# FFN width-3 convolution moved from TensorE's 64x64 products to ScalarE and VectorE taps, and down projections over eight chunks instead of four

**Trace summary.** One profiled execution on the slowest core, in us unless ns is written; L12 is line 12 of the kernel. 1 busy time (PEld: TensorE's weight loads), 2 busy tenths in 40 slices (PEclk: granted clock), 3 DMA queues, 4 the chain that ended last, 5 costly groups with the idle time before them and its releaser, 6 DMA issues.

```text
span 1419.2 us, 30160 instructions; the slowest of 8 cores (1410.6 to 1419.2 us)
## 1 busy us (share of the span) xinstructions
PE 1341.2 (95%) x10060; PEld 669.0 (47%) x10060; DVE 823.8 (58%) x1313; ACT 712.3 (50%) x1250; POOL 309.9 (22%) x817
## 2 busy tenths in 40 slices
PE   2599999999999999999998999999999999999996
PEld 1255555555544555555554444455444444444442
DVE  1177887756776253353455877878766523542347
ACT  4657777767016423323228776788721643223324
POOL 3132121113211222222221322211121122222220
PEclk9899999999999999999999999999999999999998
DMA  9778576549997352452561875544587435543544
GB/s 177 150 89 121 80 102 90 78 79 177 172 207 139 50 77 39 65 75 29 76 122 34 163 144 89 83 68 80 80 146 159 60 60 79 79 73 42 79 63 141
DMA packets 118130, 138.99 MB, mean 98 GB/s; under 512 B 28240, under 2 KB 69216, under 8 KB 117984
## 3 DMA queue, kind: packets, MB, share of 16 engines
q0 software_dynamic: 73664, 99.84, 48.4%
q1 hardware_dynamic: 44320, 37.24, 9.5%
HBM read 213.93 MB, written 12.32 MB: 159 GB/s over the span
## 4 chain that ended last, share of the span: by engine, by line
PE 88%; DMA 4%; DVE 3%; ACT 3%; issue 2%; POOL 0%; DVEq 0%; ACTq 0%; POOLq 0%
PE psb L385 38%; PE psb L644 25%; PE psb L618 5%; PE psb L439 5%; PE psb L670 4%; PE psb L562 3%; PE psb L505 3%; DMA WB<-w_ada 2%; PE psb L579 2%; PE psb L410 1%; DMA WB<-w_up 1%; ACT FT L938 1%; DVE GV L1241 1%; DVE X L1035 1%; ACT SQ L702 1%
## 5 line engine op out<-in xcount | busy, mean ns | idle before, releaser
L644 PE MATMUL psb<-H,WB 128*128 128x512 bf16 (+1 forms) x1920 | 359.2, 347 | 1.0 <-DMA WB<-w_up 0.6
L385 PE MATMUL psb<-H,WB 128*128 128x512 bf16 (+1 forms) x1896 | 358.2, 348 | 1.1 <-ACT X L892 0.5
L922 ACT ACTIVATE UPB<-psb 128x512 bf16<-128x512 f32 (+1 forms) x240 | 122.7, 531 | 361.3 <-PE psb L644 339.3
L644 PEld LDWEIGHTS psb<-H,WB 128*128 128x128 bf16 x1920 | 171.0, 98 | 185.9 <-issue 6.5
L385 PEld LDWEIGHTS psb<-H,WB 128*128 128x128 bf16 x1896 | 169.9, 98 | 181.9 <-issue 5.5
L1030 DVE SCALAR_TENSOR_TENSOR X<-psb,MOD,X 128x512 f32<-128x512 f32 x224 | 164.8, 749 | 106.4 <-PE psb L385 60.6
L1241 DVE SCALAR_TENSOR_TENSOR GV<-psb,PV,FT 128x512 bf16<-128x512 f32 (+1 forms) x120 | 71.8, 664 | 255.7 <-ACT FT L938 255.7
L385 PE MATMUL psb<-GV,WB 128*128 128x512 bf16 (+1 forms) x800 | 148.7, 347 | 0.0
L1298 POOL DMA_DIRECT2D WB<-w_in x104 | 55.9, 539 | 251.2 <-PE psb L385 119.5
L385 PEld LDWEIGHTS psb<-GV,WB 128*128 128x128 bf16 x800 | 71.8, 98 | 75.5
L702 ACT ACTIVATE SQ<-X 128x512 bf16<-128x512 f32 (+1 forms) x104 | 53.3, 548 | 87.4 <-DVE X L1030 73.0
(11 more groups left out here) (146 smaller groups left out, 1603.7 us busy)
## 6 DMA issues: line engine op xcount, KB each, us to landing
WB<-w_in POOLq DMA_DIRECT2D x104, 256.0 KB, 5.1
WB<-w_up POOLq DMA_DIRECT2D x96, 256.0 KB, 5.4
X<-xT SPq DMA_DIRECT2D x48, 256.0 KB, 5.2
WB<-w_ada POOLq DMA_DIRECT2D x48, 256.0 KB, 7.1
WB<-w_dn POOLq DMA_DIRECT2D x96, 128.0 KB, 2.9
yT<-X SPq DMA_DIRECT2D x32, 256.0 KB, 2.6
WB<-w_ro POOLq DMA_DIRECT2D x32, 160.0 KB, 4.6
UP<-US SPq DMA_DIRECT2D x64, 64.0 KB, 3.6
```

The lines of the kernel that those rows point to most:

```text
L385: ins = e.matmul(PSB[b][:, 0:ct.cn], lhsT=wt[:, k, :], rhs=rhs(k, ct), start=(k == 0), stop=(k == kc - 1))
L644: ins = e.matmul(PSB[b][:, 0:ct.cn], lhsT=wt[:, k, :], rhs=hr(k, ct), start=(k == 0), stop=(k == 7))
L922: e.activation(out=ct.halo_w(UPB, ub + GF * half + k2, 2), in_=ps(ct, "up", p, c, ct.idx), func=AF.Copy).then_inc(*up_a.up("up", p, c, ct. ...
```

**Starting point.**

- time, median of 3 (lowest to highest): 1422.09 us (1421.07 to 1424.18)
- the profiled execution's own time: 1421.06 us
- its span (slowest core; all cores 1410.6 to 1419.2): 1419.2 us
- TensorE busy: 1341.2 us, 95% of the span
- VectorE busy: 823.8 us, 58%
- ScalarE busy: 712.3 us, 50%
- GpSimd busy: 309.9 us, 22%
- TensorE's share of the chain that ended last: 88%
- mean granted TensorE clock, by core: 0.988 to 0.993

**Computes.**

```python
h = _rmsnorm(x, p["g_norm2"]) * (1 + scale2) + shift2
up = h @ p["w_up"]                                  # 1024 -> 6144 columns
up, new_ffn_buf = _causal_dwconv(ffn_buf, up, p["w_ffn_dw"], p["b_ffn_dw"])   # width 3, per channel
g, v = jnp.split(up, 2, axis=-1)
x = x + gate2 * ((jax.nn.gelu(g) * v) @ p["w_down"])   # 3072 -> 1024
```

**Modification.** The convolution leaves TensorE. ScalarE, after evicting an up tile to bf16, reads the bf16 copy back and writes the newest tap times its weight plus bias in f32 (TB), over both prompt tiles (1024 columns) in one instruction except for the first three chunks and the last. VectorE adds the two older taps with two instructions each over the same columns. Gelu then runs in place on the gate's TB, and VectorE multiplies the two TBs into GV. UPB holds four chunk pairs instead of eight, TB three. A down projection covers eight chunks (three of them instead of six), placed by `DOWNS` between the up projections of chunks; the sums of squares for the next pass move to chunks 18 to 21, and the last sweep opens four banks before it needs the last chunk.

```diff
-GF = 4
+GF = 8
 NG = 24 // GF
+NP = NG * GF
+NU, NTP, NGV = 4, 3, 12
 NK0 = 3
+NSQ = 18
+DOWNS = ((0, 0), (0, 2), (1, 1), (1, 1), (1, 1), (0, 0), (0, 0), (0, 0))
...
+        def ffn_plan():
+
+            for n in range(NP):
+                if n % GF == 0:
+                    f = 0
+                if n == 0:
+                    yield "first", 0, 0
+                elif n == NP - 1:
+                    yield "last", n, 0
+                elif n >= NK0:
+                    yield "squares", n, 0
+                    yield "up", n, 0
+                    yield "sums", n, 0
+                for _ in range(DOWNS[n % GF][0] if n >= GF else 0):
+                    yield "down", n // GF - 1, f
+                    f += 1
+                if NK0 <= n < NP - 1:
+                    yield "squares", n, 1
+                    yield "up", n, 1
+                    yield "sums", n, 1
...
+                elif n >= NK0:
+                    yield "act", n, 0
...
 TensorE
-                                for tap in range(3):
-                                    for r in range(2):
-                                        for j in range(2):
-                                            src = ct.halo_r(UPB, ub + GF * half + i - 1 + j, 2, tap)[64 * r:64 * r + 64]
-                                            ins = e.matmul(PSB[pb[r]][64 * j:64 * j + 64, 0:ct.cn], lhsT=DG3[64 * r:64 * r + 64, dk, 6 * half + 3 * j + tap, :], rhs=src, start=(tap == 0), stop=(tap == 2))
...
+                    elif what == "down":
+                        proj("dn", (p, n, i), ("w_dn", n, i), GF, gv_rhs(n), gv_ready(n), tiles, x_v)
...
 ScalarE
-                                e.activation(out=ct.tmp(FT[k]), in_=ps(ct, "cg", p, q, j, ct.idx), func=AF.Gelu_apprx_tanh, bias=pv("bfd", q * GF + j), scale=1.0).then_inc(*ffg_a.up(p, q, j, ct.idx))
...
+                def last_tap(n, half, ct):
+                    c, sl, ts = 24 * half + n, (2 * n + half) % (2 * NU), (2 * n + half) % (2 * NTP)
+                    wide = n >= NK0 and n < NP - 1
+                    if wide and ct.idx == 0:
+                        return
...
+                    elif wide:
+                        src, dst = UPB[:, sl, 2:2 + TP], TB[:, ts, 0:TP]
...
+                    e.activation(out=dst, in_=src, func=AF.Identity, bias=pv("bfd", c), scale=pv("wfd", 3 * c + 2)).then_inc(*up_a.up("tap", p, c, ct.idx))
...
+                    ins = e.activation(out=tb, in_=tb, func=AF.Gelu_apprx_tanh)
...
 VectorE
-                                e.scalar_tensor_tensor(out=ct.flat(GV, gb + j), in0=ps(ct, "cv", p, q, j, ct.idx), scalar=pv("bfd", 24 + q * GF + j), in1=ct.tmp(fa),
-                                                       op0=ALU.add, op1=ALU.mult).then_inc(*gv_v.up(p, q, j, ct.idx))
...
+                        e.scalar_tensor_tensor(out=tb, in0=at(1), scalar=pv("wfd", 3 * c + 1), in1=tb, op0=ALU.mult, op1=ALU.add).then_inc(*tick())
+                        settled()
+                        ins = e.scalar_tensor_tensor(out=tb, in0=at(0), scalar=pv("wfd", 3 * c), in1=tb, op0=ALU.mult, op1=ALU.add)
...
+                        e.tensor_tensor(out=GV[:, n % NGV, c0:c0 + cn], in0=TB[:, s0 + 1, c0:c0 + cn], in1=TB[:, s0, c0:c0 + cn], op=ALU.mult).then_inc(*gv_v.up(p, n, idx))
```

More of the change, by code:

```diff
@@ L171, in build @@
     H = alloc("H", [128, 8, NCMAX], BF16)
+    ya_at = off[0]
     YA = alloc("YA", [128, 8, NCMAX], BF16)
+    off[0] = ya_at
+    XM = alloc("XM", [128, 8, 512], F32)
+    off[0] = ya_at + 16 * NCMAX
     ST = alloc("ST", [128, NST], F32)
@@ L180, in build @@
     STAT = [alloc("STAT%d" % i, [128, 512], F32) for i in range(3)]
+    gt_at = off[0]
     GT = [alloc("GT%d" % i, [128, 512], F32) for i in range(3)]
+    off[0] = gt_at
+    FS = alloc("FS", [128, 48, NS, 2], F32)
     BT = [X[:, i, :] for i in range(8)]
@@ L292, in h_done @@
             return h_v.at(since, p, 2, 7) if ti == 2 else h_a.at(since, p, ti, ch)
[L294 to L312, removed]
+        def ffn_plan():
[17 more added lines that the diff above has]
+                    yield "sums", n, 1
+                for _ in range(DOWNS[n % GF][1] if n >= GF else 0):
+                    yield "down", n // GF - 1, f
+                    f += 1
+                if n == NK0 - 1:
+                    for k in range(NK0):
+                        yield "act", k, 1
+                        if k < 2:
+                            yield "evict", NK0, (k, 0)
+                            yield "evict", NK0, (k, 1)
+                    for k in range(NK0):
+                        yield "act", k, 2
+                    yield "evict", NK0, (0, 2)
+                    yield "evict", NK0, (1, 2)
+                elif n >= NK0:
+                    yield "act", n, 0
         def mix_plan():
@@ L333, in mix_plan, with next_squares, up_cols, gelu_cols @@
                         yield what, k
[L335 to L339, removed]
+        def next_squares(p, n, half):
+            m = 2 * (n - NSQ) + half
+            if p == NPASS - 1 or not 0 <= m < 8:
                 return []
-            return [(half, i, ct) for half in (0, 1) for ct in tiles]
+            return [(m // 4, ch) for ch in (2 * (m % 4), 2 * (m % 4) + 1)]
+        def up_cols(n, tiles):
+            if n < NK0 or n == NP - 1:
+                return [(ct.idx, ct.c0, ct.cn, (ct.idx,)) for ct in tiles]
+            return [(1, 0, TP, (0, 1))] + [(ct.idx, ct.c0, ct.cn, (ct.idx,)) for ct in tiles[2:]]
+        def gelu_cols(n, tiles):
+            if n < NK0 or n == NP - 1:
+                return [(ct.idx, ct.c0, ct.cn, (ct.idx,)) for ct in tiles]
+            return [(tiles[-1].idx, 0, tiles[-1].c0 + tiles[-1].cn, tuple(ct.idx for ct in tiles))]
         def ring_free(w, ring, n, size):
@@ L425, in sweep @@
                 lag = 2 if name == "wo" else 4
-                if name == "dn" and p < NPASS - 1:
-                    b1 = rms_open("n1", p + 1, tiles[1])
+                ahead = 4 if name == "dn" else 1
                 for rest in (False, True):
                     for f in range(8):
-                        if not rest:
+                        if not rest and f == len(got):
                             got.append(slab(refs[f], kc))
@@ L434, in sweep @@
                             ev = (name,) + key + (f, ct.idx)
[L435 to L439, removed]
+                            if rest or f >= ahead or f == 0:
+                                for g in range(ahead if not rest and f == 0 else 1):
+                                    if g > 0:
+                                        got.append(slab(refs[g], kc))
+                                    counts.bank[(name,) + key + (f + g, ct.idx)] = bank(freed, name, *key, f + g, ct.idx)
+                                    for k in range(kc - 1 if not rest and f == 0 and ahead > 1 else kc):
+                                        ready(k, ct)
+                                        ins = e.matmul(PSB[counts.bank[(name,) + key + (f + g, ct.idx)]][:, 0:ct.cn], lhsT=got[f + g][0][:, k, :], rhs=rhs(k, ct), start=(k == 0), stop=(k == kc - 1))
+                            if not rest and f < ahead and ahead > 1:
+                                ready(kc - 1, ct)
+                                ins = e.matmul(PSB[counts.bank[ev]][:, 0:ct.cn], lhsT=wt[:, kc - 1, :], rhs=rhs(kc - 1, ct), start=False, stop=True)
                             ins.then_inc(*mm.up(*ev))
[L441 to L444, removed]
                         if rest:
@@ new lines, in up_tile @@
+                def up_tile(n, half, k2, wt, m, ct):
+                    c = 24 * half + n
+                    ev = ("up", p, c, ct.idx)
+                    b = bank(up_a, *ev)
+                    counts.bank[ev] = b
+                    for k in range(8):
+                        h2_ready(k, ct)
+                        ins = e.matmul(PSB[b][:, 0:ct.cn], lhsT=wt[:, k, :], rhs=hr(k, ct), start=(k == 0), stop=(k == 7))
+                    ins.then_inc(*mm.up(*ev))
+                    mm.also("slab", m)
@@ new lines, in gv_rhs, with gv_ready @@
+                def gv_rhs(q):
+                    return lambda k, ct: ct.flat2(GV, (q * GF + k) % NGV)
+                def gv_ready(q):
+                    return lambda k, ct: w.wait_ge(*gv_v.at(p, q * GF + k, ct.idx))
+                for what, n, i in ffn_plan():
+                    if what == "first":
+                        got = {}
+                        for ct in tiles:
+                            for k2 in range(NK0):
+                                for half in (0, 1):
+                                    if ct.idx == 0:
+                                        got[k2, half] = slab(("w_up", 24 * half + k2), 8)
+                                    up_tile(k2, half, k2, *got[k2, half], ct)
+                                    if (k2, half, ct.idx) == (0, 0, 0):
+                                        rms_rest(tiles[1], "n2", p)
```

(137 more changed lines are left out.)

231 lines of the change are left out of this document (60 added, 171 removed).

**After the run.** The kernel now needs 4.0% less time.

The changed kernel takes 1366.82 us (median of 4 runs, 1362.20 to 1480.01) against 1422.65 us; the highest is a run in which the cores of one die had a lower clock, and without such runs the median is 1363.91 us, the ratio 0.9597 with a 95% interval of 0.956 to 0.9634. Timed again beside the experiments it took 1364.48 us against 1423.84, ratio 0.9589 (0.9568 to 0.961). That is about 59 us faster, where 74 had been predicted; the time lies in the stated range.

The account below looks back on a forecast made before the run. TensorE was taken to bound the kernel in the FFN, with VectorE and ScalarE about half busy. Terms: 1422 - 80 + 7 + 2 - 4 = 1347; predicted 1348 us, range 1334 to 1374.

Parts of the forecast that it names:

- The change takes 80 us off TensorE, all on the path: FFN: the convolution leaves TensorE, 74.3 us busy plus 5.6 us idle before it, all on the path setting the end.
- VectorE's tap over 1024 columns takes 1.29 us, the product 1.36, ScalarE's tap 1.24: FFN, per chunk pair: instruction times that make about 8.2 us on VectorE with gaps and about 7.5 on ScalarE.
- I allow 7 us of new waits in the first pass and 2 us in the second: FFN: TensorE waits added, 7 us before the first pass's first down, VectorE starting behind after the norm; 2 us second pass.
- The boundary between the passes gives back about 4 us: Between the two passes: squares move earlier, which should save about 4 us.
- Stretches with downs catch up: FFN stretches with down projections: a down adds 3.9 us of TensorE work per pair to 7.9, so other engines catch up.
- only regrouped: FFN down products: they stay on TensorE, merely grouped differently; no separate size given.
- The way to a slower kernel: FFN: ScalarE and VectorE wait for each other every pair, 1.8 us over 48 pairs, 86 us, about 1428; slower 0.04.

**Why the prediction was right in direction and 16 us too low.**

The forecast was 1348 us (1334 to 1374); measured were 1366.8 and, on the second occasion, 1364.5. The main cause of the gain is that the convolution leaves TensorE and PSUM altogether, 74.3 us of TensorE's time in 1440 products and the waits for banks around them; what holds it at about 59 us is that ScalarE and VectorE, which take the work over, fall behind together and make TensorE idle and then slow: 26.9 us in the two FFN stretches of core 5 by the run in which both engines had less to do. The regrouping of the down projections is the second condition of the gain: with these over four chunks again the kernel took 1403.5 us, and 20 us of gain are left.

**"The change takes 80 us off TensorE, all on the path."** The 74.3 us are gone, and the size held: with the other two engines made light (ScalarE's product and one of VectorE's taps left out) the two FFN stretches of one core shrank by 87.7 us, from 643.0 to 555.3: 74.3 us of convolution, 9.8 us of idle time and 3.6 us in which the other products were quicker. But TensorE's busy time is not the price of these products by themselves. With two thirds of the convolution's taps left out of the kernel before, TensorE had 40.0 us less convolution (34.3 instead of 74.3) and the time fell by only 12 us, where two thirds of the busy time, 49 us, had been expected; the first pass's FFN got 0.5 us shorter. There the products covered the way of twelve bank-fulls through eight banks and two other engines: 3.59 us from the first product to the next up product with three taps, 3.24 with one. The whole 80 us are to be had only because the change takes that way through PSUM out too.

**"VectorE's tap over 1024 columns takes 1.29 us, the product 1.36, ScalarE's tap 1.24."** Measured were 1281 to 1287 ns, 1358 ns and 1241 to 1244 ns. The first was scaled from rows of 512 and 128 columns of the same kind of instruction and held within 1%.

**"I allow 7 us of new waits in the first pass and 2 us in the second."** This is the step that failed, by its size: the mechanism named for it, VectorE starting behind after the norm and ScalarE's gelus waiting for it in order, is what the trace shows. Held against the kernel with both loads light, the changed one loses 22.6 us in the first pass's FFN and 4.3 in the second's, 26.9 instead of 9. With 3.7 us more saved elsewhere than forecast, these 17.9 us too little make 14.2 us on core 5 (582.2 us measured, 643 - 80 + 9 - 4 = 568 by the forecast's terms), nearly all of the 16. The one wait that the 7 us were meant for was there, where it was expected and at 7.9 us; that it came so near is partly luck, as the 7 us were an allowance and not worked out. Left out were two things. One is the clock: after that wait the granted clock stood at 0.50 for 4.6 us more, and over the two FFN stretches the same products took 8.7 us longer than in the kernel with light engines. The other is the smaller waits, which had been put down as caught up: 1.5 us for a residual addition when the first down projection begins, 1.2 us for the norm's statistics on ScalarE, 1.2 us for the last chunk's product and 3.2 us for VectorE's residual additions in the last down projection, and in the second pass 2.4 us for ScalarE's part of the norm. As to whose load it is, both count: leaving out one VectorE tap gave 13.7 us, leaving out ScalarE's product 15.5, and both 28.3. The two engines hand each chunk to and fro in fixed queues, so what one is late the other is late too: before the 7.9 us wait VectorE had stood 4.8 us for three of ScalarE's gelus, and then three of ScalarE's gelus stood 5.8 us for VectorE's taps (2.75, 1.52 and 1.52). The forecast summed each engine by itself. That their times simply add is my reading of the three sums, not shown by itself.

**"The boundary between the passes gives back about 4 us."** It did not. The squares no longer hold TensorE there (2.1 us of waits before, none now), but the eight norm instructions of VectorE (4.9 us) now stand ahead of the residual additions, and TensorE waits 3.2 us behind them, and 1.2 us for the last chunk.

**"Stretches with downs catch up."** They did, but for the waits of 1.5 and 1.2 us just named, and only because the down projections were regrouped. With down projections over four chunks the same kernel took 1403.5 us, 39 us more than the changed one: VectorE had 74.5 us more in the FFN stretches and TensorE idled 58.3 us instead of 31.9. The prediction called them "only regrouped"; for TensorE that is true, for VectorE it halves the residual additions, and two thirds of the gain hang on it.

**The way to a slower kernel**, two engines waiting for each other on every pair, appeared in small: at the first pass's start, and not on every pair.

Left open: the regrouping was not put into the kernel before by itself, so what it would be worth there, where VectorE is far from busy, is not measured. Nor was the order of the first chunks changed, which would show how much of the 7.9 us is backlog and how much is the order in which ScalarE's queue takes gelus and evictions. The clock's share was not isolated by a run of its own; 8.7 us is what the same products took longer.

**What to carry to other kernels.**

An operation's busy time on the busiest engine is its price only if nothing has to pass through banks and other engines at the same spot: look at the time from its first instruction to the next stage's first, and at what it would be with no products in between. When work moves to engines that come within some per cent of the busiest one, add up their times along one item where they hand it to and fro, look for the stage where they start behind, and price the TensorE waits with the low clock behind them: here 18.2 us more idle time came with 8.7 us more for the same products, about half as much again. Count what a regrouping does to every engine, not to the one that runs the products.

**What the runs showed of the hardware that was not expected.**

- After an idle time of 7.9 us TensorE ran at the 1.2 GHz level for about 4.6 us more before it was back at 2.4. A wait of 1.5 us later on the same core had no such stretch behind it (granted clock 1.00 in 555 to 559 us); when the same kernel was timed again, the same wait was 2.25 us, and the clock of the 8 us around and behind it was 0.84 and 0.73.
- Short breaks brought it down too, but seldom. In the kernel before with two of the three taps left out on TensorE, two breaks of 0.7 to 0.9 us stand close together at nine places of the first pass's FFN (core 5). Behind eight of them the products ran at a granted clock of 1.00, the 48 up products of a chunk pair in 7.96 us; behind one these took 9.64 us (granted clock 0.58 over 4 us). The Trainium skill describes this in "TensorE: Matmul & The Clock Gate", section "A second HAM failure mode: psum-queue depth-cycling": short breaks between groups of matmuls that cycle through banks let the clock swing; the trace agrees in that one place and not in the other eight. The other two dips of that stage each follow a wait of 2.15 us.
- ScalarE's product with scale and bias read from SBUF takes 1244 ns over 1024 columns, while gelu with neither takes 1048 ns over the same columns (core 5). By the Trainium skill ("ScalarE: Activation LUTs", section "What ACT_TABLE_LOAD costs"), each such operand adds about 93 ns to an instruction; the trace agrees, with 196 ns for two.
